# Queueing the two half slabs of w_o's last columns ahead of its third slab

**Trace summary.** One profiled execution on the slowest core, in us unless ns is written; L12 is line 12 of the kernel. 1 busy time (PEld: TensorE's weight loads), 2 busy tenths in 40 slices (PEclk: granted clock), 3 DMA queues, 4 the chain that ended last, 5 costly groups with the idle time before them and its releaser, 6 DMA issues.

```text
span 1925.2 us, 22607 instructions; the slowest of 8 cores (1918.5 to 1925.2 us)
## 1 busy us (share of the span) xinstructions
PE 1814.2 (94%) x9236; PEld 867.3 (45%) x9236; DVE 411.3 (21%) x776; ACT 330.0 (17%) x668; POOL 121.6 (6%) x149
## 2 busy tenths in 40 slices
PE   2459999999999999997999999999999999999998
PEld 2324554654444444443554444444444444444443
DVE  2312210434152121223651111111111110001024
ACT  4101211753111111002552000000000000001010
POOL 1000000100000000000010000000000000000000
PEclk9668999999999999998999999999999999999999
DMA  9999798778897766975869756876677645546747
GB/s 239 170 171 191 117 166 144 123 121 142 137 163 130 130 110 110 149 160 121 200 132 116 86 58 79 85 82 62 77 88 76 65 64 86 93 74 111 106 115 262
DMA packets 157941, 236.21 MB, mean 123 GB/s; under 512 B 7888, under 2 KB 120592, under 8 KB 153232
## 3 DMA queue, kind: packets, MB, share of 16 engines
q0 software_dynamic: 146080, 181.15, 65.8%
q1 hardware_dynamic: 10608, 45.22, 7.2%
q10 hardware_dynamic: 1152, 8.39, 1.1%
HBM read 394.89 MB, written 21.00 MB: 216 GB/s over the span
## 4 chain that ended last, share of the span: by engine, by line
PE 86%; DMA 13%; issue 1%; DVE 0%; ACT 0%; SPq 0%; POOL 0%; DVEq 0%; ACTq 0%; POOLq 0%
PE bank L626 61%; PE bank L945 16%; DMA big<-w_ada 6%; PE bank L627 4%; DMA big<-w_in 3%; DMA big<-w_o 2%; DMA big<-biasT 1%; PE bank L679 1%; DMA big<-xin 1%; PE bank L893 1%; PE bank L793 1%; PE bank L604 1%; PE bank L619 0%; PE bank L591 0%; PE bank L768 0%
## 5 line engine op out<-in xcount | busy, mean ns | idle before, releaser
L626 PE MATMUL bank<-big 128*128 128x512 bf16 x5818 | 1313.9, 377 | 12.3 <-DMA big<-w_o 9.2
L626 PEld LDWEIGHTS bank<-big 128*128 128x128 bf16 x5818 | 567.9, 98 | 686.8 <-issue 23.6
L945 PE MATMUL bank<-big 128*128 128x512 bf16 x1408 | 304.1, 379 | 0.0
L945 PEld LDWEIGHTS bank<-big 128*128 128x128 bf16 x1408 | 137.8, 98 | 166.1
L1470 DVE TENSOR_TENSOR big<-bank,big 128x512 bf16<-128x512 f32 x88 | 60.9, 692 | 535.6 <-PE bank L627 535.6
L627 PE MATMUL bank<-big 128*128 128x512 bf16 (+1 forms) x422 | 159.1, 377 | 0.0
L1129 ACT ACTIVATE big<-bank 128x512 f32<-128x512 f32 x88 | 52.5, 598 | 541.6 <-PE bank L627 541.6
L1084 ACT ACTIVATE big<-bank 128x512 bf16<-128x512 f32 x64 | 38.2, 597 | 288.6 <-PE bank L627 288.6
L1482 DVE TENSOR_TENSOR big<-bank,big 128x512 f32<-128x512 f32 x32 | 22.1, 691 | 236.6 <-ACT big L1136 228.3
L533 POOL DMA_DIRECT2D big<-w_gate x22 | 25.1, 1143 | 625.6 <-PE bank L627 572.6
L627 PEld LDWEIGHTS bank<-big 128*128 128x128 bf16 x422 | 41.3, 98 | 48.9
(11 more groups left out here) (145 smaller groups left out, 772.7 us busy)
## 6 DMA issues: line engine op xcount, KB each, us to landing
big<-w_ada POOLq DMA_DIRECT2D x24, 2048.0 KB, 18.9
big<-w_in POOLq DMA_DIRECT2D x18, 2048.0 KB, 33.3
big<-w_gate POOLq DMA_DIRECT2D x22, 1024.0 KB, 15.4
big<-w_up POOLq DMA_DIRECT2D x22, 1024.0 KB, 19.6
big<-w_down POOLq DMA_DIRECT2D x14, 1408.0 KB, 11.5
big<-xin SPq DMA_DIRECT2D x18, 1024.0 KB, 11.8
x1s<-big ACTq DMA_DIRECT2D x8, 1024.0 KB, 5.4
big<-x1s SPq DMA_DIRECT2D x8, 1024.0 KB, 11.6
```

What stands on the lines that cost most here:

```text
L626: T.matmul(ps, lhsT=lhs(k), rhs=rhs(k), start=(k == 0), stop=False)
L945: mm = T.matmul(ps[:, :], lhsT=actT[t // 4][:, k0 + k, (t % 4) * 128:(t % 4 + 1) * 128], rhs=w[:, k, :], start=(kk == 0 and k == 0), stop= ...
```

**Timings so far.**

| what | value |
|---|---|
| median of the timed runs | 1927.25 us |
| the profiled execution's own time | 1926.22 us |
| its span on the slowest core (core 3) | 1925.2 us |
| spans of the 8 cores | 1918.5 to 1925.2 us |
| TensorE busy | 1814.2 us (94%) |
| VectorE, ScalarE, GpSimd busy | 411.3, 330.0, 121.6 us |
| chain that ended last | TensorE 86%, DMA 13% |
| TensorE's idle time in the largest group of matmuls (line 626) | 12.3 us, of it 9.2 behind a load of w_o |

**Reference program.**

```python
def merge_branches(o_a, u, vb, ga, gb, P):
    o_b = spatial_gating(jax.nn.gelu(u), jax.nn.gelu(vb), P['ln_v'], P['w_s'], P['b_s'])
    m = jax.nn.sigmoid(ga) * (o_a @ P['w_pa']) + jax.nn.sigmoid(gb) * (o_b @ P['w_pb'])
    return m @ P['w_o']
...
    y = merge_branches(context_attention(q, k, v), u, vb, ga, gb, P)
    x = x + g1 * rms_norm(y, P['n_mix_post'])
    return ffn_residual(x, sh2, sc2, g2, P), k, v
```

**Modification.** In the list of slabs, `("wo", 3)` and `("wo", 4)` now stand ahead of `("wo", 2)`. All slabs keep their places and what frees them: `("wo", 2)` still takes the ring place that `("win", 8704)` gives back, `("wo", 3)` the one of `("wpa", 3)`. The matmuls and their order are the same.

```diff
-        for cb in range(3):
-            slab_o(cb)
+        slab_o(0)
+        slab_o(1)
         slab(("wo", 3), (runs(w_o[3, 0:2]), 0, 8, 512))
         slab(("wo", 4), (runs(w_o[3, 2:4]), 0, 8, 512))
+        slab_o(2)
```

**Predicted.** TensorE was taken as the limit except for one stop behind w_o's loads; 9.21 us of idle time plus 2.31 us of slower matmuls, 11.5 us together, were to be won, giving 1916.5 us, range 1913 to 1923.

**After the run.** About level: a run takes 0.36% less time than it did.

The kernel after takes 1919.93 us, the median of 7 runs (1919.06 to 1922.41); the kernel before took 1927.67 us in the 7 runs beside and before them. The ratio is 0.9964 with a 95% interval of 0.9953 to 0.9975, so about 7 us of 1927: a small gain that is clear of the noise. The medians take in every run, the ratio only those in which neither die was slowed (five of the seven before, all seven after). The forecast was 1916.5 us with a range of 1913 to 1923.

What follows compares the result with a forecast made beforehand.

Steps and rivals of the forecast that it cites:

- The stop ahead of block 3 would go, with its slow matmuls: TensorE's stop before w_o's block 3 goes: 9.21 us of idle time and 2.31 us of slower matmuls, 11.5 us together.
- The halves would go into a time in which the DMA engines run empty: Block 3's two half slabs, 2.1 MB, go some 28 us earlier; DMA engines 18% busy at 36 GB/s from 844 to 854.
- Block 2 would land near 872 to 873 and be in time: w_o's block 2, issued about 854 beside 1 MB of x, takes some 18 us and lands before its matmuls at 875.09.
- a spill of 2 to 4 us: Half slabs and loads ahead not through by 854: a short stop ahead of w_o's block 2, 8 us of gain left.
- The slowest core would be among those that win most: The slowest core waits 9.2 us, the other seven 7.4 to 9.2, so nearly the whole gain shows in the slowest.
- The time would end on the other side: w_o's block 2 lands 12 us late or more, at 887 or after: stop only moved, about 1930 us; over 2% slower 0.01.

**Why the prediction was right in direction and range, and where a term was off.**

**The main cause.** Before the change, w_o's last three loads could not be issued until the gate projection was read, at 854.03 us, though the DMA engines had been 18% busy for the 10 us before; block 3's two halves lay behind block 2 on the queue, and TensorE stood still for 9.2 us. The change issues the two halves some 28 us earlier, as soon as their own places are free, and the DMA share in those last 10 us rises to 1.05. That this, and not the new order, is the gain was shown by a kernel with the new order whose three loads were held and issued together: TensorE stopped for 12.9 us and the kernel took 1929.3 us against 1926.3 before. The measured gain is about 7 us (ratio 0.9964).

**The stop ahead of block 3 would go, with its slow matmuls: right.** 9.21 us of idle time and 2.3 us of matmuls at a lower clock were to be won, 11.5 us in all. Block 3 waits on no core any more. The whole sum is there where nothing takes its place: with 1 MB less to load between 825 and 854 us the kernel took 1914.1 us, and with both 1 MB loads of x held until block 2 had landed 1914.7 us, against 1926.3 before; the ratio is 0.9942 in both, some 11 us, and no core waited for w_o. (The prediction spoke of 16 matmuls in 5.71 us behind the old stop; the line it read has 15, and so has the one with 3.40, so the difference stands.)

**The halves would go into a time in which the DMA engines run empty: true of 10 of the 28 us.** From 824 to 844 the DMA share was 1.02 already in the kernel before, and only from 844 to 854 was it 0.18. In those 10 us the DMA engines moved 36 GB/s before and, filled, 171 GB/s after: 1.35 MB more, where the change had put 2.1 MB ahead of block 2. The rest was still to be moved when block 2 was issued; the halves landed a median of 32.2 us after their issue, at about 857.

**Block 2 would land near 872 to 873 and be in time: wrong on half the cores.** The prediction put 3.1 MB, block 2 and one load of x, behind block 2's issue, and some 18 us at 176 GB/s. On the slowest core the load needed 24.7 us and landed at about 877.6, where its matmuls were due at about 874.1; on the others it needed 19.0 to 24.0 us, and on four cores it was in time. This is the term that was mis-sized. The rate was not the fault: 215 and 205 GB/s were moved in the 20 us behind 854. It was the bytes. The DMA queues of the slowest core from 852.9 to 877.6, q0 with the slabs and q1 with the loads of x (packets, MB, share of the 16 engines' time):

```profile
q0 software_dynamic: 756, 2.96, 71.6%
q1 hardware_dynamic: 288, 2.10, 24.2%
```

That is 5.1 MB, at 206 GB/s. Block 2 is 2.1 of the 2.96 MB, so some 0.86 MB of the halves were still ahead of it. And the 2.10 MB of x are two loads and not one: the second, for token tile 1, was issued at 867.8 and landed after 9.7 us. So two terms were missing, some 0.9 MB of halves and 1 MB of x, and the low rate made up for a part of them: 3.1 MB at 206 GB/s would have taken 15 us. By the shares of engine time, an estimate, the leftover of the halves cost block 2 some 5 us and the second load of x some 3 us.

Neither term makes block 2 late alone. With one 1 MB load of gate rows taken out of the time ahead of block 2's issue, no halves were left and block 2 needed 18.2 us, though the second load of x was issued 3.3 us before it landed. With both loads of x held until it had landed it needed 17.2 us, although the halves were then still late and 2.8 MB of slabs had to be moved. So the cause is the sum of loads on full DMA engines, not one neighbour; whether one load of x less would be enough was not run. The Trainium skill, "DMA: Bandwidth & Descriptors", section "Issuing engines are not separate DMA queues", says that DMAs started by different engines run on the same 16 DMA engines and interleave. The trace agrees: x comes from SyncE's queue and the slabs from GpSimd's, and holding back the loads of x cut block 2's time from 24.7 to 17.2 us.

**What this cost.** On the slowest core the new stop is 3.64 us, and the 15 matmuls shown behind it take 5.05 instead of 3.40 us, 1.65 more: 5.3 us given back. 11.5 - 5.3 is 6.2 us, and the slowest core of the new execution also reached the last issue 1.1 us earlier than that of the old one (852.89 against 854.03). Together 7.3 us; the spans differ by 7.2 us. The 1.1 us are not the change's: the matmul that frees the halves' places started as much earlier, at 824.20 against 825.35, before anything had been issued in the new order. The prediction named a spill of 2 to 4 us that leaves 8 us of gain as the way in which its sum might fail, and that is what came; its range held for that reason.

**The slowest core would be among those that win most: wrong.** In each pair of neighbouring cores one reaches this stretch later, and the slowest core is one of these four. They had the longer stops to lose (8.8 to 9.2 us against 7.4 to 8.2), but they are also the ones whose loads take longest. In the profiled executions their spans fell from a mean of 1923.9 to 1916.6 us, 7.3 us, and those of the early four from 1919.6 to 1910.0 us, 9.6 us. After the change the late cores 0, 2, 5 and 6 stop for 1.7 to 3.6 us and end at 1915.3 to 1918.0 us; cores 1, 3, 4 and 7 have no stop at all and end at 1909.5 to 1910.8 us.

**The time would end on the other side: did not come.** For that, block 2 had to land 12 us late or more; it landed 3.6 us late at most.

**What to carry to other kernels.**

On a queue that issues in order, a load whose place is free should not stand behind one that waits for its place; sort such a list by when the places come free, and then look at who is due first. Size the gain by the idle DMA time ahead of the wait as well as by the stop: a late load starts behind whatever was moved ahead of it, so count all bytes from the first early issue to the moment the last load is due, those that another queue issues in the middle of it too. A load that is needed later, taken out of a full stretch, can be worth more than half of what the reordering was: here 1 MB less gave a ratio of 0.9942 where the reordering alone gave 0.9964, some 4 us more.

**What the runs showed of the hardware that was not expected.**

- In all six profiled executions one core of each neighbouring pair (0 and 1, 2 and 3, 4 and 5, 6 and 7) reaches the end of the gate projection 2.6 to 5.1 us after the other. In the kernel after, block 2 was issued at 854.18 and 850.63 us on cores 0 and 1 and took 24.0 and 20.2 us to land; on cores 4 and 5 it was issued at 849.32 and 853.99 us and took 19.0 and 22.7 us, so the later core also has the slower load. Which one is late changes: cores 0, 2, 5 and 6 here, 1, 3, 5 and 7 in the kernel with the gate row later. The Trainium skill, "HBM Reference", section "Specifications (TRN2)", says that the two cores of a pair share the bandwidth of one HBM domain; the pairing of the times fits that, but no run here varied the load of one core alone, so it is not shown.
- A short stop costs either nothing more or some 1.7 us of slower matmuls, and its length alone does not tell which. In the kernel after, a stop of 2.96 us on core 0 was followed by 15 matmuls in 3.40 us, one of the same 2.96 us on core 2 by 14 in 5.08 us, and one of 3.64 us on core 6 by 15 in 5.05 us, with a mean granted clock of 1.00 (the 2.4 GHz level) on core 0 and 0.83 (a mix of it with the 1.2 GHz level) on the two others in the window from 874 to 884. With only one half slab ahead, a stop of 2.19 us was followed by 5.08 us and one of 1.93 us by 3.40 us. For the stops of 1.7 to 3.6 us in these two kernels the clock's part of the price was therefore 0 to 1.7 us.
